# A hybrid encoder layer on eight cores: the order of the weight slots behind and inside the head stage is changed

## Chip, cores and metric

One Trainium2 chip, all eight cores, one launch. The metric is the device time in microseconds of the slowest core. Cores 0 to 3 each own 128 frames of the prompt, core 4 owns the sample, and cores 5 to 7 repeat core 4; every core reads nearly all of the weights for itself.

## The reference

```python
mod = jax.nn.silu(c) @ ada_w + ada_b
shift, scale, gate = jnp.split(mod, 3, axis=-1)
h = rms_norm(x, norm_w) * (1 + scale[:, None, :]) + shift[:, None, :]
z = h @ w_in                                   # 2048 x 12304
(qkv_a, gate_a, b_a, a_a, q_b, k_b, v_b, gate_b, m_a, m_b) = jnp.split(z, _split_points(), axis=-1)
o_a, new_buf, s_new = gdn_branch(qkv_a, gate_a, b_a, a_a, conv_buf, s0, ...)   # conv, gated delta rule, 8 heads
q = rms_norm(q_b, q_norm_w); k = rms_norm(k_b, k_norm_w)                       # per head
o_b = band_attention(q, k_all, v_all, q_pos, k_pos, rel_bias) * jax.nn.silu(gate_b)
merged = jax.nn.sigmoid(m_a) * (o_a @ w_proj_a) + jax.nn.sigmoid(m_b) * (o_b @ w_proj_b)
y = x + gate[:, None, :] * (merged @ w_out)
```

The width is 2048, with 8 heads of 128 in each branch. There are 512 prompt frames, and 32 sample frames behind 256 cached ones. Everything is float32. The outputs are y, the last three rows ahead of the convolution, the delta rule's state and the new k and v rows.

## The kernel before

**Stages.** The kernel is written by hand with semaphores; no scheduler moves anything. A first stage computes two thirds of `mod` (the scale and shift) from `ada_w` and the normalised, turned `x` into `H` (each value as two fp32r numbers, `Hh` and `Hl`, whose sum is the fp32 value). Behind it the program is a list of 576 weight *slots* (`weight_slots`), each one 128x512 tile of a weight matrix, 256 KB. All engines walk this one list in the same order. A slot is loaded by SyncE (`load`) into one of six landing places (ten behind the last key or value slot, `LAND_IN`), in the order of the list; a load waits until the slot that held its place before is split or, for a gate slot, used. ScalarE then writes the slot's high half (`split_hi`, L520, into `whi` or a free part of `Oh` or `H`), VectorE or GpSimd its low half (`split_lo`, L527; which of them is counted out by `POOL_SHARE`: 9 of 12 to GpSimd in the heads, 7 of 12 up to the window's end, 2 of 12 behind it), and TensorE does three matmuls for high by high, high by low and low by high (`three`, L1802). `split_ends` says how many slots the split runs ahead of TensorE: 3 in the heads, 2 in the key and value stage, 5 in the tail.

**Kinds of slots.** A `unit` slot belongs to one of the 8 delta-rule heads: four each for k, v and q. Those of k and v run over all 512 frames (12 matmuls, L1826), those of q over the core's own frames (L1821, L1823). An `own` slot is one sixteenth of a block of 512 columns of `z` for the core's own frames (3 matmuls): 14 such blocks give the gates, the merge gates and the queries of branch B. A `kv` slot does four times three matmuls, for the keys and values of all 512 frames, in banks 0 to 3. A `gate` slot is a tile of the last third of `ada_w`: it isn't split but read in fp32, with `cz` (the vector silu(c), 32 columns wide) as the stationary side, so it takes a strip of 32 columns of the array (`gate_slot`, L1797; strip `k % 4`). `proj_a`, `proj_b` and `out` slots are tiles of the three last weights.

**Places.** Each quarter of a wide slot and each narrow slot counts as one *place*, and every other step of every engine is tied to a place: within a head by the table `STEP`, in the attention of branch B by `BAND` (from the end of the key block, `K_AT`, and of the value block, `V_AT`), and otherwise by `end_of`. On each engine such a step runs in order behind what stands at that place. So a change of the list moves all of it.

**Order of the list.** 8 heads with 12 unit slots and 20 own slots each (blocks 0 to 9); own blocks 10 and 11 alone; then the key and value blocks `kv` 0 to 3 with two own slots (blocks 12, 13), two gate slots, or one or two `proj_a` slots between their slots; then the rest of `proj_a`, `proj_b` block by block, and `out`. In `kv` 1 runs the score part of the attention of heads 0 to 3, in `kv` 2 its value part, in `kv` 3 the score part of heads 4 to 7, and over the rest of `proj_a` and the start of `proj_b` its value part.

**The gate's row.** A gate block c sums its 16 slots in bank `NAT`, then VectorE copies the bank to `mrow` (`gate_row`, L1149), TensorE multiplies it by a matrix of ones, which spreads the sum to all 128 rows (`gate_spread`, L1713), and VectorE adds `ada_b` (`gate_add`, L1157). The next block waits for that addition. Own blocks 12 and 13 and `proj_a` 0 to 2 use the same bank.

**The merge.** Behind each block j of `proj_b` VectorE makes the merged values (`merge`, L1173 and L1174), TensorE turns them (`merged_turn`), ScalarE and VectorE write their two halves into `H` (`merged_high`, `merged_low`), and `out` reads them.

Of the kernel before, what the change touches and what calls it, by code (L numbers as in the profile page):

```python
# [54 lines left out]
def weight_slots():  # L55
# [74 lines left out]
for at, (what, b, *_) in enumerate(SLOTS):  # L130
# [5 lines left out]
    count = 8 if at > WINDOW_END else 6 if what == "unit" or (what == "own" and b < 12) else 4  # L136
# [22 lines left out]
def low_turns():  # L159

    turns, counts, credit = [], {"lo_dve": 0, "lo_pool": 0}, 0
    for n in range(len(SLOTS)):
# [3 lines left out]
        credit += POOL_SHARE[(n >= AT["own", 10, 0]) + (n > WINDOW_END)]  # L166
# [57 lines left out]
IDENT, UPPER, BLOCK, PAIR, LEVEL2, ROWS_A, ROWS_B, STACK_A, STACK_B = 0, 1, 2, 3, 4, 7, 8, 9, 10  # L224
# [4 lines left out]
def constants():  # L229
# [7 lines left out]
    out[PAIR] = -1.0 * ((r % CH // 2 == c % CH // 2) & (r % CH > c % CH))  # L237
# [40 lines left out]
def hybrid_layer(nc, io):  # L278
    ctx = ExitStack()
    with ctx:  # L280
# [41 lines left out]
        ones = sb("ones", [P, P])  # L322
# [580 lines left out]
        def _(dve):  # L903
# [256 lines left out]
            def merge_a(j):  # L1160

                def go():
                    dve.wait_ge(s["used"], LAST_SLOT["proj_a", j] + 1)
                    dve.wait_ge(s["own_free"], 10)
                    stt(sig[:, j, :], sig[:, j, :], 1.0, bank(PROJ_A_BANK[j]), ALU.add, ALU.mult).then_inc(s["mrg_a"], 1)
                return go

            def merge(j):
                def go():
# [26 lines left out]
            steps += [(end_of("gate", c), gate_row(c)) for c in range(4)] + [(end_of("gate", c) + 4, gate_add(c)) for c in range(4)]  # L1196
# [775 lines left out]
```

## Time and profile before

| what | us |
|---|---|
| median of three runs | 1091.99 |
| lowest and highest run | 1083.27, 1096.28 |
| profiled execution, device time | 1089.98 |
| its span, core 0 (the slowest) | 1088.2 |
| spans of the other cores | 1073.0 to 1084.5 |

A row of the page or of a view is of core 0 in the profiled execution, with times from the span's start. The device time is 1.8 us longer than the span. PE is TensorE's matmuls, PEld its weight loads, DVE VectorE, ACT ScalarE, POOL GpSimd, SPq SyncE's queue. A PE that is busy isn't PE at its peak: matmuls overlap in the records, so work is counted here by the distance from one matmul's start to the next. The stages of rows 2 below are one head; own blocks 10 and 11; `kv` 0, 1, 2 and 3; the rest of `proj_a` with `proj_b`; and `out`.

### The profile page before, as it was taken

The page shows a single profiled execution, that of the slowest core. Times are in us where ns is not written, and L with a number is a line of the kernel's source. Part 1 is how long each engine was busy: PE and PEld are TensorE (multiplying, and loading weights), DVE is VectorE, ACT ScalarE, POOL GpSimd, SP SyncE. Part 2 cuts the span into 40 slices and gives each one's busy share as a digit, 9 for nine tenths or more (in the row PEclk, how much of TensorE's full clock was granted, in tenths as well). Part 3 has the DMA queues.
Part 4 walks back from the last instruction along what each step waited for, and adds up shares of the span by engine and source line. Part 5 has one row for each costly group of instructions (what it writes and reads, how often), then busy time and mean ns, then how long its engine had stood idle before and what let it go on. Part 6 is the DMA issues. An engine that isn't in the chain of part 4 may idle for free.

```text
span 1088.2 us, 17346 instructions; the slowest of 8 cores (1073.0 to 1088.2 us)
## 1 busy us (share of the span) xinstructions
PE 969.8 (89%) x6584; PEld 683.1 (63%) x6584; DVE 507.7 (47%) x931; ACT 451.8 (42%) x975; POOL 547.6 (50%) x513
## 2 busy tenths in 40 slices
PE   2586866999999999999999999999999997998877
PEld 0131133768787787878787866886555555777644
DVE  1012245464635455455546484346202118448866
ACT  1231123545455454545454555443312113446654
POOL 2002235675757676757676687567312128542212
PEclk9989868999999999999999999999999998999999
DMA  9899942555656555655556477567764665678996
GB/s 242 257 313 276 315 134 63 141 160 135 167 139 166 134 153 134 163 138 144 154 128 173 124 207 222 162 192 210 205 182 151 179 194 156 158 220 218 291 268 221
DMA packets 137605, 200.99 MB, mean 185 GB/s; under 512 B 11293, under 2 KB 63766, under 8 KB 136884
## 3 DMA queue, kind: packets, MB, share of 16 engines
q1 hardware_dynamic: 129024, 184.59, 59.9%
q10 hardware_dynamic: 8052, 14.66, 4.3%
q0 software_dynamic: 448, 0.65, 0.5%
q8 instruction: 52, 0.85, 0.3%
q14 instruction: 29, 0.24, 0.1%
HBM read 197.20 MB, written 2.66 MB: 184 GB/s over the span
## 4 chain that ended last, share of the span: by engine, by line
PE 64%; DMA 16%; DVE 7%; POOL 6%; issue 4%; ACT 2%; SPq 1%; ACTq 0%; POOLq 0%; DVEq 0%
PE ps L1802 26%; PE ps L1826 16%; DMA wide_raw<-in_ada_w 9%; PE ps L1546 3%; POOL wlo L527 3%; PE ps L1787 3%; PE ps L1488 3%; PE ps L1797 2%; DMA raw<-in_w_in 2%; PE ps L1821 2%; DVE wlo L527 2%; DMA raw<-in_w_out 2%; PE ps L1617 1%; DVE H L527 1%; PE ps L1604 1%
## 5 line engine op out<-in xcount | busy, mean ns | idle before, releaser
L527 POOL TENSOR_TENSOR wlo<-raw,whi 128x512 fp32r<-128x512 f32 x213 | 292.0, 1381 | 261.8 <-ACT whi L520 261.2
L1802 PE MATMUL ps<-whi,H 128*128 128x512 f32 x892 | 326.6, 414 | 20.6 <-POOL wlo L527 9.1
L520 ACT ACTIVATE whi<-raw 128x512 fp32r<-128x512 f32 x340 | 208.9, 632 | 243.9 <-DMA raw<-in_w_in 124.1
L1802 PEld LDWEIGHTS ps<-whi,H 128*128 128x128 f32 x892 | 169.0, 190 | 90.8 <-issue 24.8
L527 DVE TENSOR_TENSOR wlo<-raw,whi 128x512 fp32r<-128x512 f32 x127 | 109.6, 868 | 186.6 <-ACT whi L520 186.1
L1802 PE MATMUL ps<-wlo,H 128*128 128x512 f32 x446 | 176.1, 395 | 0.0
L1826 PE MATMUL ps<-H,whi 128*128 128x512 f32 x352 | 119.6, 422 | 0.0
L1787 PE MATMUL ps<-wide_raw,cz 128*32 128x512 f32 x256 | 72.5, 744 | 46.6 <-DMA wide_raw<-in_ada_w 45.3
L527 POOL TENSOR_TENSOR Ol<-raw,Oh 128x512 fp32r<-128x512 f32 x69 | 93.3, 1361 | 40.8 <-ACT Oh L520 40.6
L1802 PEld LDWEIGHTS ps<-wlo,H 128*128 128x128 f32 x446 | 85.1, 191 | 12.2 <-issue 0.5
L1456 POOL TENSOR_TENSOR H<-xT,H 128x512 fp32r<-128x512 f32 x16 | 23.2, 1468 | 123.4 <-ACT H L819 123.4
L520 ACT ACTIVATE Oh<-raw 128x512 fp32r<-128x512 f32 x96 | 59.1, 634 | 33.8 <-PE ps L1826 20.1
L1826 PE MATMUL ps<-H,wlo 128*128 128x512 f32 x176 | 71.4, 406 | 0.0
L1826 PEld LDWEIGHTS ps<-H,whi 128*128 128x128 f32 x352 | 62.9, 195 | 12.0
L1787 PEld LDWEIGHTS ps<-wide_raw,cz 128*32 128x32 f32 x256 | 10.3, 119 | 89.3 <-DMA wide_raw<-in_ada_w 79.3
L1802 PE MATMUL ps<-Oh,H 128*128 128x512 f32 x132 | 54.2, 424 | 0.4 <-POOL Ol L527 0.3
L1826 PE MATMUL ps<-H,Oh 128*128 128x512 f32 x160 | 53.6, 416 | 0.0
L1009 DVE TENSOR_TENSOR Vn<-U,ps 64x128 f32<-64x128 f32 x64 | 18.2, 285 | 55.1 <-PE ps L1604 54.9
L1797 PE MATMUL ps<-raw,cz 128*32 128x512 f32 x128 | 36.7, 604 | 4.1 <-DVE kB L1157 4.1
L1017 DVE SCALAR_TENSOR_TENSOR St<-St,glb,ps 128x128 f32<-128x128 f32 x64 | 22.1, 345 | 38.1 <-PE ps L1617 37.8
L1826 PEld LDWEIGHTS ps<-H,wlo 128*128 128x128 f32 x176 | 34.1, 194 | 7.9
L527 DVE TENSOR_TENSOR Ol<-raw,Oh 128x512 fp32r<-128x512 f32 x27 | 27.5, 1019 | 12.0 <-ACT Oh L520 11.8
(300 smaller groups left out, 1565.0 us busy)
## 6 DMA issues: line engine op xcount, KB each, us to landing
raw<-in_w_in SPq DMA_DIRECT2D x384, 256.0 KB, 3.4
wide_raw<-in_ada_w SPq DMA_DIRECT2D x64, 512.0 KB, 9.8
raw<-in_ada_w SPq DMA_DIRECT2D x64, 256.0 KB, 3.4
raw<-in_w_out SPq DMA_DIRECT2D x40, 256.0 KB, 7.4
raw<-in_w_proj_a SPq DMA_DIRECT2D x24, 256.0 KB, 4.9
raw<-in_w_proj_b SPq DMA_DIRECT2D x20, 256.0 KB, 4.9
sig<-in_x ACTq DMA_DIRECT2D x4, 1024.0 KB, 11.7
gA<-in_w_out SPq DMA_DIRECT2D x12, 256.0 KB, 7.8
```

The lines of the kernel that those rows point to most:

```text
L520: act.activation(by_block(part(n, 0)), by_block(landing(n)), ACT.Copy).then_inc(s["hi"], 1)
L527: eng.tensor_tensor(by_block(part(n, 1)), by_block(landing(n)), by_block(part(n, 0)).bitcast(F32), ALU.subtract).then_inc(s[sem], 1)
L1009: dve.tensor_tensor(Vn[r, n % 2, :], U[r, n // 2, :], ps[r, STA, 0:P], ALU.subtract).then_inc(s["vn"], 1)
L1017: stt(S, S, glb[:, n % 2, h, t:t + 1], ps[:, STA, P:2 * P], ALU.mult, ALU.add).then_inc(s["ss_new"], 1)
L1456: pool.tensor_tensor(Hl[:, k, :], xT[:, k, :], Hh[:, k, :].bitcast(F32), ALU.subtract).then_inc(s["h_lo"], 1)
L1488: return pe.transpose(out, in_, eye[0:k, 0:k])
L1546: ins = mm(ps[o * CH:(o + 1) * CH, NAT + t // 2, at + i * CH:at + (i + 1) * CH], left[r, t, :], right(r, t), start=True, stop=True)
L1787: ins = mm(ps[32 * j:32 * j + 32, 2 * (c % 2) + half, :], cz[:, k, :], wide_raw[:, m % ADA_RING, half * SLOT:(half + 1) * SLOT], start=k = ...
L1797: mm(ps[32 * j:32 * j + 32, NAT, :], cz[:, k, :], landing(n), start=k < 4, stop=k >= KT - 4).then_inc(s["used"], 1)
L1802: ins = mm(out, x, part(n, low), start=first and m == 0, stop=final and m == 2)
L1821: mm(ps[:, ui % 2, 0:2 * Q_COLS].rearrange("p (a n) -> p a n", a=2), part(n, 0)[:, w], H[:, k, :, cols], start=k == 0, stop=k == KT - 1, s ...
L1826: ins = mm(ps[:, ui % 2, :], part(n, low)[:, w], x[:, k, :], start=k == 0 and m == 0, stop=k == KT - 1 and m == 2)
```

## The change

The head stage takes 24 own slots for each head in place of 20, the four more in the third unit (q), so own blocks 0 to 11 lie in the heads and a head has 60 places in place of 56. Own blocks 12 and 13 stand alone behind the heads, where 10 and 11 stood, in banks 2 and 3. In `kv` 0 to 2 the 64 gate slots stand in groups of four behind every third slot; `kv` 3 has two `proj_a` slots behind each of its 16 slots, so two are left behind the window in place of 16. All four gate blocks sum in one bank, each with its own row: `cz` has the vector at column 3 of 35, and block c reads 32 columns from 3 - c. One copy of the bank to `mrow` follows. The rows are spread behind the window, in the first part of `proj_b`: VectorE copies a column of a constant into `pick`, TensorE multiplies, VectorE adds, four times. `proj_b` does heads 0 to 3 of all four blocks first and then heads 4 to 7, in four banks, and the merged values are turned in `LEV` and `NAT`.

```diff
-    fill = [slot for b in range(10) for slot in block("own", b)]
+    fill = [slot for b in range(12) for slot in block("own", b)]
     for h in range(HEADS):
-        slots += mixed([("unit", h, u, c) for u in range(3) for c in range(4)], fill, [2] * 8 + [1] * 4)
-    slots += block("own", 10) + block("own", 11)
-    fill = block("own", 12) + block("own", 13)
-    for c in range(4):
-        fill += block("gate", c)
+        slots += mixed([("unit", h, u, c) for u in range(3) for c in range(4)], fill, [2] * 12)
+    slots += block("own", 12) + block("own", 13)
+    fill = [slot for c in range(4) for slot in block("gate", c)]
     for j in range(4):
         fill += block("proj_a", j, HEADS)
-    counts = [2] * 52 + [1] * 8 + [0] * 4
...
+    counts = [0, 4, 0] * 16 + [2] * 16
     slots += mixed([slot for b in range(4) for slot in block("kv", b)], fill, counts) + fill
-    for kind, count in (("proj_b", HEADS), ("out", KT)):
+    for half in (0, 4):
         for j in range(4):
-            slots += block(kind, j, count)
+            slots += block("proj_b", j, HEADS)[half:half + 4]
+    for j in range(4):
+        slots += block("out", j)
...
-        while end < len(SLOTS) and end <= n + LEAD[PLACES[n]] and PART_BEFORE[end] < n:
+        while end < len(SLOTS) and sum(SPLIT[n + 1:end + 1]) <= LEAD[PLACES[n]] and PART_BEFORE[end] < n and (LAND_BEFORE[end] < n or SPLIT[LAND_BEFORE[end]]):
...
-            def gate_row(c):
-                def go():
-                    dve.wait_ge(s["used"], LAST_SLOT["gate", c] + 1)
+            def gate_rows():
+                dve.wait_ge(s["used"], LAST_SLOT["gate", 3] + 1)
+                dve.tensor_copy(mrow[:, :], bank(NAT)).then_inc(s["gate_row"], 1)
+
+            def gate_pick(c):
+                def go():
                     if c:
                         dve.wait_ge(s["gate_ps"], c)
-                    dve.tensor_copy(mrow[:, :], ps[:, NAT, :]).then_inc(s["gate_row"], 1)
+                    dve.tensor_copy(pick[:, :], con[:, PICK, c:c + 1].to_broadcast([P, P])).then_inc(s["gate_pick"], 1)
                 return go
...
-            steps += [(end_of("gate", c), gate_row(c)) for c in range(4)] + [(end_of("gate", c) + 4, gate_add(c)) for c in range(4)]
+            steps.append((end_of("gate", 3), gate_rows))
+            steps += [(SPREAD + 5 * c, gate_pick(c)) for c in range(4)] + [(SPREAD + 5 * c + 3, gate_add(c)) for c in range(4)]
...
-                    pe.wait_ge(s["gate_row"], c + 1)
-                    mm(bank(NAT), ones[:, :], mrow[:, :], start=True, stop=True).then_inc(s["gate_ps"], 1)
-                return go
-            steps += [(end_of("gate", c) + 3, gate_spread(c)) for c in range(4)]
+                    pe.wait_ge(s["gate_pick"], c + 1)
+                    if c:
+                        pe.wait_ge(s["gate_sb"], c)
+                    else:
+                        pe.wait_ge(s["mrg_a"], 4)
+                    mm(bank(NAT), pick[:, :], mrow[:, :], start=True, stop=True).then_inc(s["gate_ps"], 1)
+                return go
+            steps += [(SPREAD + 5 * c + 1, gate_spread(c)) for c in range(4)]
...
                 if k == 0 and c == 0:
-                    pe.wait_ge(s["own_free"], 14)
-                if k == 0 and c:
-                    pe.wait_ge(s["gate_sb"], c)
+                    pe.wait_ge(s["u_sb"], HEADS)
                 j = k % 4
-                mm(ps[32 * j:32 * j + 32, NAT, :], cz[:, k, :], landing(n), start=k < 4, stop=k >= KT - 4).then_inc(s["used"], 1)
+                mm(ps[32 * j:32 * j + 32, NAT, :], cz[:, k, 3 - c:35 - c], landing(n), start=c == 0 and k < 4, stop=c == 3 and k >= KT - 4,
+                   skip_group_check=True).then_inc(s["used"], 1)
```

TensorE's row in the third unit of head 0, before, from the last row of a q slot (`H,Ol`, 132 columns) over one own slot (the three of 128x512) to a step of the head's own chain (L1546) and the next q slot:

```order
L1823 MATMUL ps<-H,Ol 128x132
L1802 MATMUL ps<-Oh,H 128x512
L1802 MATMUL ps<-Ol,H 128x512
L1802 MATMUL ps<-Oh,H 128x512
L1546 MATMUL ps<-Sm,Mn 64x64 x8
L1546 MATMUL ps<-con,Sm 64x64 x8
L1821 MATMUL ps<-H,whi 128x264
```

And after the change at the same place:

```order
L1830 MATMUL ps<-H,wlo 128x132
L1809 MATMUL ps<-whi,H 128x512
L1809 MATMUL ps<-wlo,H 128x512
L1809 MATMUL ps<-whi,H 128x512
L1546 MATMUL ps<-X,Tm 64x64 x8
L1809 MATMUL ps<-whi,H 128x512
L1809 MATMUL ps<-wlo,H 128x512
L1809 MATMUL ps<-whi,H 128x512
L1828 MATMUL ps<-H,whi 128x264
```

A second own slot stands between two q slots, behind a step of the chain.

TensorE's row in the value block `kv` 1, before, with one gate group (`raw,cz`) between two quarters of a `kv` slot (`whi,H` and `wlo,H`):

```order
L1802 MATMUL ps<-whi,H 128x512 x2
L1802 MATMUL ps<-wlo,H 128x512
L1802 MATMUL ps<-whi,H 128x512
L1797 MATMUL ps<-raw,cz 32x512 [waits own_free,landed1]
L1797 MATMUL ps<-raw,cz 32x512 [waits landed2]
L1802 MATMUL ps<-whi,H 128x512 [waits lo_dve]
L1802 MATMUL ps<-wlo,H 128x512
L1802 MATMUL ps<-whi,H 128x512 x2
```

And in the same block after the change:

```order
L1809 MATMUL ps<-whi,H 128x512
L1803 MATMUL ps<-raw,cz 32x512 [waits landed3]
L1803 MATMUL ps<-raw,cz 32x512 [waits landed4]
L1803 MATMUL ps<-raw,cz 32x512 [waits landed5]
L1803 MATMUL ps<-raw,cz 32x512 [waits landed0]
L1809 MATMUL ps<-whi,H 128x512 [waits lo_pool]
L1809 MATMUL ps<-wlo,H 128x512
L1809 MATMUL ps<-whi,H 128x512 x2
```

The gate slots of a group of four follow one another, with a `kv` slot on either side. In the whole program the gate slots stand in 35 groups before (27 of two or three, 8 of one, each with something else on TensorE between it and the next) and in 20 after (13 of four, 2 of three, 1 of two, 4 of one), since some steps of the chains fall inside a group.

TensorE's row at the start of `proj_b`, before, with the first two slots (`Oh` and `Ol` are the attention's output, three matmuls a slot) and a turn of one attention head's output (`o_b`) behind them:

```order
L1802 MATMUL ps<-whi,Oh 128x512 [waits kv_free_dve,o_lo,kv_free_act,lo_dve]
L1802 MATMUL ps<-wlo,Oh 128x512
L1802 MATMUL ps<-whi,Ol 128x512
L1802 MATMUL ps<-whi,Oh 128x512 [waits o_lo,lo_pool]
L1802 MATMUL ps<-wlo,Oh 128x512
L1802 MATMUL ps<-whi,Ol 128x512
L1488 MATMUL ps<-con,o_b 128x128 [waits o_lo,p_max,on_b]
```

And after:

```order
L1809 MATMUL ps<-whi,Oh 128x512 [waits kv_free_dve,o_lo,kv_free_act,lo_pool]
L1809 MATMUL ps<-wlo,Oh 128x512
L1809 MATMUL ps<-whi,Ol 128x512
L1717 MATMUL ps<-mrow,pick 128x512 [waits mrg_a,gate_pick]
L1809 MATMUL ps<-whi,Oh 128x512 [waits o_lo,lo_dve]
L1809 MATMUL ps<-wlo,Oh 128x512
L1809 MATMUL ps<-whi,Ol 128x512
```

Behind the first slot now stands the first spread of a gate row (`mrow,pick`), which waits for the last `proj_a` block's merge (`mrg_a`) and for VectorE's copy (`gate_pick`); three more follow, five places apart.

## Rows read from the trace of the kernel before

**Rows 1.** The page, busy time of each engine, its share of the span.

```profile
PE 969.8 (89%) x6584; PEld 683.1 (63%) x6584; DVE 507.7 (47%) x931; ACT 451.8 (42%) x975; POOL 547.6 (50%) x513
```

**Rows 2.** Windows, whole core, by stage; the first row names the columns.

```profile
core 0: us, PE busy (x) PEld busy (x) DVE busy (x) ACT busy (x) POOL busy (x), PEclk, DMA share, GB/s
344.30:402.40 58.10, 58.10 (x570) 46.12 (x563) 30.20 (x69) 29.41 (x73) 40.58 (x41) 1.00 0.56 148
634.70:673.60 38.90, 34.24 (x356) 23.82 (x349) 27.02 (x46) 23.82 (x53) 31.43 (x26) 1.00 0.79 226
673.60:744.20 70.60, 70.58 (x323) 57.32 (x323) 27.72 (x41) 31.23 (x55) 40.60 (x33) 1.00 0.63 175
744.20:820.10 75.90, 69.92 (x287) 40.98 (x287) 27.20 (x49) 18.18 (x36) 29.83 (x33) 1.00 0.71 211
820.10:901.70 81.60, 74.14 (x312) 44.00 (x313) 12.63 (x25) 14.89 (x28) 17.59 (x15) 1.00 0.58 172
901.70:970.80 69.10, 66.00 (x270) 50.82 (x271) 37.40 (x55) 26.39 (x49) 43.84 (x42) 0.95 0.58 159
970.80:1020.30 49.50, 43.79 (x209) 34.70 (x208) 42.29 (x60) 32.32 (x61) 17.34 (x11) 0.97 0.88 248
1020.30:1083.70 63.40, 50.91 (x197) 35.70 (x195) 44.56 (x62) 37.01 (x63) 14.19 (x10) 0.97 0.91 267
```

**Rows 3.** The chain of waits in order of time: start us, us, what.

```profile
702.48 39.93 PE ps L1802 x176
```

**Rows 4.** Timeline of PE, matmuls with 32 columns: start us, us, engine, line, count.

```profile
40.87 1.92 PE L1787 MATMUL ps<-wide_raw,cz 128*32 128x512 f32 x16
...
793.47 1.06 PE L1797 MATMUL ps<-raw,cz 128*32 128x512 f32 x6
...
801.53 0.39 PE L1802 MATMUL ps<-whi,H 128*128 128x512 f32 x1
801.85 1.05 PE L1797 MATMUL ps<-raw,cz 128*32 128x512 f32 x4
802.83 0.50 PE L1802 MATMUL ps<-whi,H 128*128 128x512 f32 x1
...
830.42 1.04 PE L1797 MATMUL ps<-raw,cz 128*32 128x512 f32 x2
```

**Rows 5.** PE's waits in 674 to 902 us: total us, times, longest us.

```profile
PE ps L1802 <- DVE kB L1065: 4.1, 1, 4.1
PE ps L1797 <- DVE kB L1157: 4.1, 3, 2.3
PE ps L1802 <- POOL wlo L527: 3.3, 4, 1.1
PE ps L1802 <- DVE vB L1065: 1.4, 1, 1.4
```

**Rows 6.** Timeline of POOL, the third unit of one head and behind it.

```profile
391.46 4.29 POOL L527 TENSOR_TENSOR wlo<-raw,whi 128x512 fp32r<-128x512 f32 x3 [0.85 <-ACT whi L520]
...
396.96 4.49 POOL L527 TENSOR_TENSOR wlo<-raw,whi 128x512 fp32r<-128x512 f32 x3
...
413.15 1.09 POOL L1324 TENSOR_TENSOR kbg<-k_nat,stk 128x512 f32<-128x512 f32 x1
```

**Rows 7.** All instructions of L527: duration in ns, min/median/max.

```profile
L527 POOL TENSOR_TENSOR wlo<-raw,whi x213: 1261/1294/1903, 140.4 to 1078.5; 128x512 fp32r<-128x512 f32 x107
L527 DVE TENSOR_TENSOR wlo<-raw,whi x127: 675/693/1774, 139.4 to 1078.1; 128x512 fp32r<-128x512 f32 x127
```

**Rows 8.** Timeline: a gate spread, its addition, a small DVE step, splits in the tail.

```profile
822.88 1.02 PE L1713 MATMUL ps<-mrow,ones 128*128 128x512 f32 x2
...
823.94 0.69 DVE L1157 TENSOR_TENSOR kB<-ps,kB 128x512 f32<-128x512 f32 x1 [3.42 <-PE ps L1713]
...
832.08 0.29 DVE L1131 TENSOR_TENSOR Ol<-ps,Oh 128x128 fp32r<-128x128 f32 x1 [0.40 <-ACT Oh L741]
...
976.59 5.16 DVE L527 TENSOR_TENSOR wlo<-raw,whi 128x512 fp32r<-128x512 f32 x3
```

More of the change, by code:

```diff
@@ L135 @@
         continue
-    count = 8 if at > WINDOW_END else 6 if what == "unit" or (what == "own" and b < 12) else 4
+    count = 8 if at > WINDOW_END else 6 if what == "unit" or what == "own" else 4
     turn = sum(SPLIT[:at]) % count
@@ L165, in low_turns @@
             continue
-        credit += POOL_SHARE[(n >= AT["own", 10, 0]) + (n > WINDOW_END)]
+        credit += POOL_SHARE[(n >= AT["own", 12, 0]) + (n > WINDOW_END)]
         sem = "lo_pool" if credit >= 12 else "lo_dve"
@@ L236, in constants @@
     out[BLOCK] = same
-    out[PAIR] = -1.0 * ((r % CH // 2 == c % CH // 2) & (r % CH > c % CH))
+    out[PICK] = r % 32 == c
     out[ROWS_A] = (r < CH) & (c >= 0)
@@ L321, in hybrid_layer @@
         mrow = sb("mrow", [P, SLOT])
-        ones = sb("ones", [P, P])
+        pick = sb("pick", [P, P])
         rows = sb("rows", [P, 2, P])
@@ L652, in go @@
                 def go():
-                    z = ps[:, 2 + b % 2 if b < 12 else NAT, :]
+                    z = ps[:, 2 + b % 2, :]
                     act.wait_ge(s["used"], LAST_SLOT["own", b] + 1)
@@ L1164, in go @@
                     dve.wait_ge(s["own_free"], 10)
[L1165 removed]
+                    stt(sig[:, j, :], sig[:, j, :], 1.0, bank(NAT), ALU.add, ALU.mult).then_inc(s["mrg_a"], 1)
                 return go
@@ L1832, in own @@
                     pe.wait_ge(s["ada_row"], 8)
-                if k == 0 and 2 <= b < 12:
+                if k == 0 and b >= 2:
                     pe.wait_ge(s["own_free"], b - 1)
-                if k == 0 and b == 12:
-                    pe.wait_ge(s["u_sb"], HEADS)
-                if k == 0 and b == 13:
-                    pe.wait_ge(s["own_free"], 13)
                 if b == 0:
                     pe.wait_ge(s["h_lo"], k + 1)
-                three(ps[:, 2 + b % 2 if b < 12 else NAT, :], Hh[:, k, OWN], Hl[:, k, OWN], n, k == 0, k == KT - 1).then_inc(s["used"], 1)
+                three(ps[:, 2 + b % 2, :], Hh[:, k, OWN], Hl[:, k, OWN], n, k == 0, k == KT - 1).then_inc(s["used"], 1)
             def kv(n, b, k, t):
@@ L1857, in proj_a @@
                 if k == 0 and j == 0:
-                    pe.wait_ge(s["gate_sb"], 4)
-                if k == 0 and j in (1, 2):
+                    pe.wait_ge(s["gate_row"], 1)
+                if k == 0 and j:
                     pe.wait_ge(s["mrg_a"], j)
-                if k == 0 and j == 3:
-                    pe.wait_ge(s["kv_free_act"], 4)
-                    pe.wait_ge(s["kv_free_dve"], 4)
                 if j == 0:
                     pe.wait_ge(s["o_lo"], k + 1)
-                three(bank(PROJ_A_BANK[j]), Oh[:, k, :], Ol[:, k, :], n, k == 0, k == HEADS - 1).then_inc(s["used"], 1)
+                three(bank(NAT), Oh[:, k, :], Ol[:, k, :], n, k == 0, k == HEADS - 1).then_inc(s["used"], 1)
             def proj_b(n, j, k):
@@ L1871, in proj_b @@
                     pe.wait_ge(s["kv_free_dve"], 4)
-                if k == 0 and j >= 2:
-                    pe.wait_ge(s["mrg"], j - 1)
                 if j == 0:
                     pe.wait_ge(s["o_lo"], HEADS + k + 1)
-                three(bank(PROJ_BANK[j % 2]), Oh[:, HEADS + k, :], Ol[:, HEADS + k, :], n, k == 0, k == HEADS - 1).then_inc(s["used"], 1)
+                three(bank(PROJ_BANK[j]), Oh[:, HEADS + k, :], Ol[:, HEADS + k, :], n, k == 0, k == HEADS - 1).then_inc(s["used"], 1)
             def out(n, j, k):
```

32 lines of the change are left out of this document (16 added, 16 removed).

## The prediction

> **What bounds the kernel now.** I read the page first: TensorE is busy for 89% of the span, GpSimd 50%, VectorE 47%, ScalarE 42% [rows 1]. So the matmuls are the first thing to count, and then what stands between them. The windows by stage [rows 2] show where that is. In a head TensorE is busy for all of its 58.1 us, with GpSimd at 40.6 and the DMA engines at a share of 0.56. Own blocks 10 and 11, alone, take 38.9 us. The three stages of `kv` 0 to 2 take 70.6, 75.9 and 81.6 us, `kv` 3 takes 69.1, the projections 49.5 with VectorE at 42.3 and DMA at 0.88, and `out` 63.4 with DMA at 0.91. The eight heads are bound by TensorE, the last two stages by transfers and splits together, and the stages between by TensorE with waits.
>
> The price of a matmul comes from the chain of waits, which has 176 of them in 39.93 us without a pause [rows 3]: 0.227 us each. So an own, `proj` or `out` slot (three) is 0.68 us and a `kv` slot (twelve) 2.72 us. Own blocks 10 and 11 hold 32 x 0.68 = 21.8 us of work in 38.9 us: they wait for their loads and splits.
>
> **Heads, +24 us.** Each gets four more own slots: 4 x 0.68 = 2.7 us, and 0.3 for the handovers between the two kinds of slot, so 8 x 3.0 = 24. This takes TensorE as the bound. Beside it, three of the four new low halves go to GpSimd. In the third unit it makes them back to back, three in 4.29 us and three in 4.49 [rows 6], 1.43 to 1.50 each where most take 1.29 [rows 7]; if it set the pace there, a head would cost 3 x 1.50 = 4.5 and all of them 36. I stay near TensorE's end, because the stretch also gets four more places of the chains' steps, which give GpSimd time, and because it has 17 us free in a head [rows 2]. Bounds: 22 and 36.
>
> **Own blocks 12 and 13 alone, 0 us.** They stand where 10 and 11 stood, with the same splits and ring of six places; the steps of head 7 beside them move by four places. Bounds: -3 and +3.
>
> **`kv` 0 to 2, -44 us.** They take 228.1 us now. Own blocks 12 and 13 leave: 32 x 0.68 = 21.8. A gate group goes from the last matmul ahead of it at 801.53 to the next one at 802.83 [rows 4], less 0.23 for that matmul: 1.07. A slot makes two records, and a group of one, two or three slots takes the same, 1.04, 1.05 and 1.06 us, with each on a strip of its own; sixteen records of the first stage, eight matmuls on four strips, take 1.92 us, so four side by side take one turn as well [rows 4]. So the groups count and not the slots: from 35 to 20, 15 x 1.07 = 16.1 us. Three of the four spreads leave for the tail, 3 x 1.02 [rows 8] = 3.1. The waits for their additions, 4.1 us [rows 5], go too: one copy of the bank is left, which `proj_a` waits for two key slots later. Half of the 3.3 us in which TensorE waited for GpSimd's splits goes, 1.6, since the gate slots' neighbours have fewer splits to make.
>
> Against it: at a block's start TensorE waits for the banks of the block before, 4.1 us once and 1.4 once [rows 5]; now nothing stands between two blocks in two of three cases. I take 1.5 at each of three, 1.0 less than now. Head 7's last states fall on gate places that are shorter than an own slot: +1.5. And seven slots, 1.84 MB, are wanted in 3 x 2.72 + 1.07 = 9.2 us, 199 GB/s, where the stages now move 172 to 211: +2.2 for late loads. Sum: -21.8 - 16.1 - 3.1 - 4.1 - 1.6 - 1.0 + 1.5 + 2.2 = -44.0. Bounds: -52, and -34, if groups of four were dearer and the waits stayed.
>
> **`kv` 3, +11 us.** It gets 14 more `proj_a` slots, 14 x 0.68 = 9.5. GpSimd gets 7 of 12 of their splits, 8 x 1.29 = 10.5 us of work in about as much new time, in a stage where it is already busy for 43.8 of 69.1 us with the scores' masks and squares: +2.5 for waits. The fourth spread leaves, -1.0. Bounds: 8.5 and 19.
>
> **Tail ahead of `out`, -3 us.** The 14 slots are gone: -9.5. Four spreads come in: 4 x 1.02 = +4.1. For each, VectorE copies a column to `pick` and adds. The copy isn't in the trace; its nearest row is a 128x128 step at 0.29 us, and it can't be under nothing or over the 0.69 of a 128x512 one [rows 8], so 0.2 to 2.8 us for four; I take 1.2, with 2.8 for the additions. The spread waits for the copy and the next copy for the spread, and behind them on VectorE stand the splits for `proj_b`; it is busy for 42.3 of 49.5 us [rows 2]. Of these 4 us half shows: +2. The first spread also waits for the last `proj_a` block's merge, with `proj_b` behind it. The halves of `proj_b` keep as many slots beside the attention's value part as before (four of them, sixteen, and the two of `proj_a`), so its chain is covered as now, and the merges come every four slots in place of eight: both 0. Bounds: -9.5 and +8, if every spread waits behind a split of 1.7 us (three in 5.16 [rows 8]) twice.
>
> **`out`, -3 us.** Nothing in it changes. But 14 loads, 3.7 MB, move from a part at a DMA share of 0.88 to one at 0.58 [rows 2], and ten places can be full when `out` starts. At 267 GB/s 3.7 MB are 14 us; the tail's time is set by splits and turns as well, so I take a fifth. Bounds: -7 and +2.
>
> **Sum.** +24 + 0 - 44 + 11 - 3 - 3 = -15 us. The profiled execution took 1089.98 us (span 1088.2), so 1075 by its own time; the median of the runs lies 2 us above it, and I predict 1077.
>
> **Rivals.** *The splitters set the pace of the heads.* The low half reads two tiles in SBUF on either engine. In the trace VectorE's takes 0.69 us in the median and up to 1.77, GpSimd's 1.29 and up to 1.90 [rows 7], so they slow one another at times. If in the third unit one always waits for the other, four more slots cost 3 x 1.29 + 0.69 = 4.6 us, 37 for all heads, 13 more than above: 1090. Against it, TensorE has no idle time in a head, and GpSimd's mean there is 70%. The Trainium skill (SBUF — State Buffer, "Who interferes with whom") says that a VectorE instruction with two SBUF inputs and a GpSimd one that reads SBUF hold a shared port one after the other; by that rule the time would be the 1090 of this rival. The trace's longest values agree, its medians don't.
>
> *The backlog isn't worked off* (the slower side). GpSimd's two scalings of k, 1.09 us each (one in rows 6), stand at place 66 of a head, which was place 10 of the next head and is now place 6, right behind the fuller third unit. If the new 4.5 us and these 2.2 both reach TensorE, a head costs 6.7, 54 in all, 30 more than above: 1107. It decides from 24 + 15 = 39 us for eight heads, 4.9 a head: above that the kernel is slower. For it speaks the back to back row of GpSimd; against it, that the next head's first slots are wide (2.72 us each) and need one split.
>
> *The middle and the tail run freely.* If the -52 of the middle and the -7 of `out` come, the kernel takes 1065, and with the -9.5 of the tail 1058. For it: DMA at 0.88 and 0.91 in the last stages; against: VectorE's load there.
>
> *The groups don't fuse.* If a fourth strip takes a turn of its own, 13 groups of four cost 13 x 1.0 more: 1090. The row at 40.87 speaks against it.
>
> **How the numbers follow.** I give my forecast 0.43, the free run 0.20, the splitters 0.17, the backlog 0.13, no fusing 0.07. The terms' bounds, taken together as independent, make 1066 to 1098; with the rivals I go from 1058 to 1100, which leaves out the backlog's full price and little else. A measurement of this kernel can tell about 1% from no change. Below 1081 lie three quarters of the forecast and all of the free run, 0.52; above 1103 the backlog and a little, 0.14; 0.34 lies between.
>
> **What would show it.** In the windows by stage: a head at 61 us (62.7 with the splitters as bound, 64.8 with the backlog); own blocks 12 and 13 at 39; `kv` 0 to 2 together at 184; `kv` 3 at 80; then 46 and 60. A group of four at 1.05 us in the timeline. No wait of TensorE for a gate addition in the middle. Wrong would be a wait for GpSimd's splits in the heads, a wait of over 2 us at each spread, or `out` as long as now.

## The result, and the profile after

The changed kernel takes 1127.43 us (median of four runs, 1122.07 to 1133.52), the kernel before 1090.28 beside it: ratio 1.0345, 95% interval 1.0258 to 1.0432. It is slower by 37 us. The forecast was 15 us faster, with a range that ended at 1100. In two of the executions of the experiments below, one of e3 (1179.55 us) and one of e7 (1146.31), the cores of one die ran at a lower granted clock; they are left out.

The windows by stage of the changed kernel, core 0 (its span is 1117.4 us; the slowest core took 1122.7), in the same eight kinds of stretch as [rows 2]; after head 0 of 81.5 us come heads 1 to 7 (two are shown), the own blocks alone, `kv` 0, 1, 2 and 3, the tail and `out`:

```profile
core 0: us, PE busy (x) PEld busy (x) DVE busy (x) ACT busy (x) POOL busy (x), PEclk, DMA share, GB/s
147.40:228.90 81.50, 64.90 (x390) 48.07 (x389) 48.51 (x67) 35.71 (x81) 54.27 (x47) 0.87 0.41 108
228.90:291.50 62.60, 61.45 (x581) 48.14 (x573) 33.90 (x69) 31.49 (x76) 44.89 (x42) 1.00 0.57 151
...
354.80:418.30 63.50, 61.74 (x580) 48.21 (x575) 31.56 (x69) 31.21 (x76) 45.01 (x44) 1.00 0.57 154
...
671.20:713.30 42.10, 31.79 (x307) 23.35 (x299) 25.97 (x42) 23.54 (x51) 29.09 (x24) 0.98 0.72 210
713.30:780.20 66.90, 59.34 (x261) 41.50 (x262) 13.44 (x27) 11.78 (x23) 14.44 (x14) 0.93 0.48 142
780.20:852.30 72.10, 62.58 (x270) 43.01 (x270) 23.70 (x44) 16.71 (x34) 29.32 (x32) 0.93 0.56 168
852.30:922.50 70.20, 59.91 (x285) 43.50 (x285) 10.86 (x21) 15.46 (x28) 18.76 (x17) 0.96 0.55 180
922.50:1006.20 83.70, 76.05 (x310) 58.50 (x310) 39.81 (x59) 32.70 (x61) 53.10 (x48) 0.95 0.59 161
1006.20:1052.10 45.90, 37.36 (x175) 28.27 (x176) 36.49 (x57) 26.17 (x51) 14.41 (x10) 0.93 0.75 223
1052.10:1113.00 60.90, 50.10 (x197) 36.05 (x195) 44.67 (x62) 35.03 (x61) 12.66 (x9) 0.97 0.85 261
```

Against core 0 before, whose stages are in [rows 2] or were cut the same way:

| stretch | before | after | measured | predicted |
|---|---|---|---|---|
| eight heads | 482.9 | 523.8 | +40.9 | +24 |
| own blocks alone | 38.9 | 42.1 | +3.2 | 0 |
| `kv` 0 to 2 | 228.1 | 209.2 | -18.9 | -44 |
| `kv` 3 | 69.1 | 83.7 | +14.6 | +11 |
| tail before `out` | 49.5 | 45.9 | -3.6 | -3 |
| `out` | 63.4 | 60.9 | -2.5 | -3 |
| ahead of the heads | 151.8 | 147.4 | -4.4 | 0 |

These sum to +29.3 us, the difference of the two spans (29.2). Two terms are far off, the heads by 17 us and `kv` 0 to 2 by 25.

In a head TensorE was busy for all of 58.1 us; in the second one shown it is now busy for 61.7 of 63.5. Over heads 1 to 7 its busy time grows by 3.6 us a head, and it idles for 1.5. In `kv` 0 to 2 it idles for 27.4 of 209.2 us (13.5 of 228.1 before), and the granted clock, 1.00 before, is 0.93, 0.93 and 0.96. TensorE's waits from 713.3 to 922.5 us:

```profile
PE ps L1809 <- DVE kB L1062: 13.0, 2, 6.7
PE ps L1809 <- ACT eN L661: 5.9, 1, 5.9
PE ps L1488 <- POOL kB L1390: 4.9, 1, 4.9
PE ps L1684 <- ACT shared L732: 3.6, 1, 3.6
PE ps L1662 <- ACT qT L717: 3.2, 2, 2.9
```

With four smaller rows (1.2 and 0.3 of them for splits) they are 33.3 us. But the 5.9 us for L661 end with the first matmul of `kv` 0, so they lie in the stage before, the own blocks alone:

```profile
713.30 0.77 PE L1809 MATMUL ps<-whi,H 128*128 128x512 f32 x1 [5.93 <-ACT eN L661]
```

That leaves 27.4 us in `kv` 0 to 2. Before they were 13.3, the four rows of [rows 5] and one of 0.4 us. The waits for the gate additions, 4.1 us, are gone, as forecast. What grew is the wait for the copies of a finished block's banks (L1062, VectorE's), 13.5 us at three block ends in place of 5.6. What is new are 11.7 us for steps of the attention: L732 and L717 are ScalarE's, L1390 is GpSimd's. One of the block ends, the end of `kv` 0, on ScalarE, VectorE and TensorE:

```profile
772.31 0.63 ACT L517 ACTIVATE whi<-raw 128x512 fp32r<-128x512 f32 x1 [4.44 <-DMA raw<-in_w_in]
775.55 0.63 ACT L517 ACTIVATE whi<-raw 128x512 fp32r<-128x512 f32 x1 [2.61 <-DMA raw<-in_w_in]
777.52 0.63 ACT L517 ACTIVATE whi<-raw 128x512 fp32r<-128x512 f32 x1 [1.34 <-DMA raw<-in_w_in]
...
778.05 1.05 ACT L675 COPY kB<-ps 128x512 f32<-128x512 f32 x2
```
```profile
772.97 0.69 DVE L524 TENSOR_TENSOR wlo<-raw,whi 128x512 fp32r<-128x512 f32 x1 [2.08 <-ACT whi L517]
...
778.18 0.69 DVE L524 TENSOR_TENSOR wlo<-raw,whi 128x512 fp32r<-128x512 f32 x1 [4.52 <-ACT whi L517]
778.79 1.28 DVE L1062 COPY kB<-ps 128x512 f32<-128x512 f32 x2
```
```profile
780.22 0.77 PE L1809 MATMUL ps<-whi,H 128*128 128x512 f32 x1 [6.28 <-DVE kB L1062]
780.78 0.63 PE L1809 MATMUL ps<-wlo,H 128*128 128x512 f32 x1
```

TensorE ended the block at 773.94, and the copies could have started then. But ScalarE first makes two more splits, each as its load lands, at 775.5 and 777.5 (one at 772.3 came before), and only then copies; VectorE's copies stand behind the low half of the last of them, at 778.2. That last split is for the slot `kv` 1, 2, six slots behind `kv` 1, 0 in the list: the diff's new rule for how far splits run ahead counts split slots alone, so two key slots ahead reach across a group of four gate slots. Six slots ahead is a landing place that has just been used. In SyncE's list of loads its transfer is issued at 773.7, when the low half of `kv` 1, 0 (from 772.97, 0.69 us) had freed the place, three microseconds behind the load before it.

At the end of `kv` 2, with 6.7 us the longest wait, the copies also stand behind splits, but here the group of four has a part in it, which e4 tests. It holds four of the six landing places until it is used (911.8 to 912.8). SyncE issues the loads of the next two `proj_a` slots at 912.85, TensorE ends the block at 915.8, and the loads land at 919.2:

```profile
912.85 0.80 SPq L496 DMA_DIRECT2D raw<-in_w_proj_a  x2
919.20 1.15 ACT L517 ACTIVATE whi<-raw 128x512 fp32r<-128x512 f32 x2 [6.04 <-DMA raw<-in_w_proj_a]
920.26 1.05 ACT L675 COPY kB<-ps 128x512 f32<-128x512 f32 x2
922.50 0.76 PE L1809 MATMUL ps<-whi,H 128*128 128x512 f32 x1 [6.72 <-DVE kB L1062]
```

The groups themselves are as cheap as forecast: eight records of four gate slots take 1.06 us together.

```profile
767.20 1.06 PE L1803 MATMUL ps<-raw,cz 128*32 128x512 f32 x8
```

### The profile page after: what moved, and what is told of

It reads as the page before. It is cut to its first block, busy times and chain, and to the rows that moved or that the text cites. A ratio compares the mean times of both kernels' runs of the same rounds, so it can differ in the third digit from the quotient of the medians.

```text
span 1122.7 us, 17338 instructions; the slowest of 8 cores (1108.2 to 1122.7 us)
## 1 busy us (share of the span) xinstructions
PE 969.6 (86%) x6584; PEld 688.1 (61%) x6584; DVE 500.0 (45%) x920; ACT 446.8 (40%) x975; POOL 563.6 (50%) x524
## 4 chain that ended last, share of the span: by engine, by line
PE 48%; DMA 19%; DVE 11%; POOL 11%; ACT 5%; issue 5%; SPq 1%; ACTq 0%; POOLq 0%; DVEq 0%
PE ps L1809 21%; PE ps L1833 12%; DMA wide_raw<-in_ada_w 9%; DMA raw<-in_w_in 7%; POOL wlo L524 6%; PE ps L1795 2%; PE ps L1546 2%; PE ps L1488 2%; ACT whi L517 2%; DVE wlo L524 2%; PE ps L1803 2%; DMA raw<-in_w_out 1%; POOL Ol L524 1%; PE ps L1604 1%; SPq L496 1%
## 5 line engine op out<-in xcount | busy, mean ns | idle before, releaser
L1809 PE MATMUL ps<-whi,H 128*128 128x512 f32 x812 | 300.7, 422 | 31.3 <-DVE kB L1062 10.8
L1833 PE MATMUL ps<-H,whi 128*128 128x512 f32 x512 | 173.6, 420 | 0.0
L524 POOL TENSOR_TENSOR Ol<-raw,Oh 128x512 fp32r<-128x512 f32 x79 | 106.9, 1362 | 67.0 <-ACT Oh L517 66.8
L1833 PE MATMUL ps<-H,wlo 128*128 128x512 f32 x256 | 102.3, 400 | 0.0
L1833 PEld LDWEIGHTS ps<-H,whi 128*128 128x128 f32 x512 | 89.0, 193 | 15.9
L1809 PEld LDWEIGHTS ps<-wlo,H 128*128 128x128 f32 x406 | 79.7, 196 | 13.4 <-issue 1.2
L1809 PE MATMUL ps<-Oh,H 128*128 128x512 f32 x212 | 82.2, 421 | 0.4 <-POOL Ol L524 0.4
L517 ACT ACTIVATE Oh<-raw 128x512 fp32r<-128x512 f32 x106 | 63.4, 634 | 5.3 <-DMA raw<-in_w_in 4.5
L1833 PEld LDWEIGHTS ps<-H,wlo 128*128 128x128 f32 x256 | 49.0, 191 | 11.2
L1809 PEld LDWEIGHTS ps<-Oh,H 128*128 128x128 f32 x212 | 40.1, 189 | 9.5 <-POOL Ol L524 1.2
L1809 PE MATMUL ps<-Ol,H 128*128 128x512 f32 x106 | 41.8, 394 | 0.0
L1828 PE MATMUL ps<-H,whi 128*128 128x264 f32 x128 | 35.4, 352 | 1.1 <-POOL wlo L524 1.1
```

Of the source, the lines that this page charges most:

```text
L517: act.activation(by_block(part(n, 0)), by_block(landing(n)), ACT.Copy).then_inc(s["hi"], 1)
L524: eng.tensor_tensor(by_block(part(n, 1)), by_block(landing(n)), by_block(part(n, 0)).bitcast(F32), ALU.subtract).then_inc(s[sem], 1)
L1809: ins = mm(out, x, part(n, low), start=first and m == 0, stop=final and m == 2)
L1828: mm(ps[:, ui % 2, 0:2 * Q_COLS].rearrange("p (a n) -> p a n", a=2), part(n, 0)[:, w], H[:, k, :, cols], start=k == 0, stop=k == KT - 1, s ...
L1833: ins = mm(ps[:, ui % 2, :], part(n, low)[:, w], x[:, k, :], start=k == 0 and m == 0, stop=k == KT - 1 and m == 2)
```

## The experiments

All are edits of the kernel before or of the changed one. Each ratio is to the kernel before, in runs on the same chip. e1 to e4 ran on one chip and e5 to e8 on another, so between the two groups ratios are compared and not times. Stages are those of core 0.

**e1, the heads alone.** The kernel before with

```diff
-    fill = [slot for b in range(10) for slot in block("own", b)]
+    fill = [slot for b in range(12) for slot in block("own", b)]
...
-        slots += mixed([("unit", h, u, c) for u in range(3) for c in range(4)], fill, [2] * 8 + [1] * 4)
+        slots += mixed([("unit", h, u, c) for u in range(3) for c in range(4)], fill, [2] * 12)
...
-    counts = [2] * 52 + [1] * 8 + [0] * 4
+    counts = [0] * 16 + [2] * 36 + [1] * 8 + [0] * 4
```

and own blocks 12 and 13 alone, in banks 2 and 3.

> The kernel before with the head part of the change alone: 24 own slots a head, own blocks 12 and 13 alone behind the heads, and the first key block without any fill between its slots; gates, window and tail as before. Theory A (the heads cost what the trace of the changed kernel shows, 62.6 to 63.9 us each, some 5.2 more, and own blocks alone 3 more): heads +42, own +3, kv 0 -22 for its 32 own slots, so 23 us over the kernel before, ratio 1.021. Rival B (24 us for all heads, as predicted; the extra of the changed kernel comes from elsewhere): 24 - 22, ratio 1.002. In both kv 1 and 2 stay at 76 and 82 us.

Measured: 1120.47 us, ratio 1.0264 (1.0230 to 1.0297). Heads 526.7, own 38.2, `kv` 0 49.5, `kv` 1 and 2 159.0. Rival B, 1.002, is refuted. Theory A is near, though its 1.021 lies just under the interval: the heads cost 44 us more and the first key block gives 21 back, while the own blocks alone take no longer than before (38.2, 38.9 before), where A had 3 us more. Three quarters of the changed kernel's loss are in this part. The rest of the change, taken as the difference of two ratios, adds 0.8%, which isn't clear of the noise, as the two intervals overlap.

**e2, the copies ahead of the splits.**

```diff
-            steps += [(end_of("kv", b), kv_evac(b)) for b in range(4)]
+            steps += [(end_of("kv", b) - 1, kv_evac(b)) for b in range(4)]
```

This is VectorE's line; ScalarE's has the same edit.

> The changed kernel with the copies of the key and value banks one place earlier, so ahead of the splits that go out with the next slot, on ScalarE and VectorE. Theory A (TensorE waits 6.3 and 6.7 us at two block boundaries because the copies are queued behind the split of a slot whose load has not landed): both fall to 1.5 to 2 us, the half clock behind them goes, kv 0 to 2 fall from 209 to 196, the total by 10 to 14 us (ratio to the changed kernel 0.989). Rival B (the loads are what is late, the copies only show it): the wait comes back within the next slots as a wait for splits, kv 0 to 2 stay above 205.

Measured: 1130.05 us, ratio 1.0356 (1.0283 to 1.0430), no gain. The waits at block ends fell from 13.5 us to 9.1 (3.7, 0.5 and, at the end of `kv` 2, 4.9), not to the 1.5 to 2 each that A expected, while the wait for `shared` rose from 3.6 to 5.5 and those for `eN` and L1390 hardly changed. The costliest rows:

```profile
PE ps L1809 <- ACT eN L661: 6.0, 1, 6.0
PE ps L1684 <- ACT shared L732: 5.5, 1, 5.5
PE ps L1488 <- POOL kB L1390: 5.3, 1, 5.3
PE ps L1809 <- DVE kB L1062: 4.9, 1, 4.9
PE ps L1809 <- ACT kB L675: 3.7, 1, 3.7
```

`kv` 0 to 2 took 204.9 us (209.2), with 23.5 of them idle (27.4), just at the 205 that B named. So one split less ahead of the copies takes off 4 us of idle time: ScalarE's copies at the end of `kv` 0 now stand behind the split before that, whose load is late as well (TensorE ends the block at 784.7, the split starts at 786.7), and the other waits stay.

**e3, the old rule for the lead.**

```diff
-        while end < len(SLOTS) and sum(SPLIT[n + 1:end + 1]) <= LEAD[PLACES[n]] and PART_BEFORE[end] < n and (LAND_BEFORE[end] < n or SPLIT[LAND_BEFORE[end]]):
+        while end < len(SLOTS) and end <= n + LEAD[PLACES[n]] and PART_BEFORE[end] < n and (LAND_BEFORE[end] < n or SPLIT[LAND_BEFORE[end]]):
```

> The changed kernel with the kernel before's rule for how far the splits run ahead: two slots of the list, gate slots counted, in place of two split slots. Theory A (the in-order queues of ScalarE, VectorE and GpSimd hold steps behind splits that wait for late loads, at the block ends, at own block 13, and in the attention's steps: 33 us of TensorE's waits in kv 0 to 2): most of these waits go, kv 0 to 2 fall from 209 to about 185, the total by 20 us. Rival B (a split queued later is late itself, once per group of four: 0.63 us on ScalarE and 0.69 to 1.29 on the other engine behind it): 16 groups x 1 us, so the total stays within 5 us of the changed kernel.

Measured: 1111.16 us (median of three), ratio 1.0195 (1.0144 to 1.0245), against 1.0345 (1.0258 to 1.0432) for the changed kernel. `kv` 0 to 2:

```profile
712.70:774.20 61.50, 56.81 (x262) 39.75 (x262) 13.36 (x28) 11.51 (x22) 14.41 (x14) 1.00 0.57 160
774.20:842.40 68.20, 59.16 (x270) 40.99 (x270) 23.22 (x45) 17.74 (x36) 30.80 (x33) 0.97 0.65 190
842.40:908.50 66.10, 59.17 (x285) 42.21 (x285) 11.14 (x21) 15.78 (x29) 19.53 (x17) 0.97 0.57 179
```

195.8 us, 13.4 less, where A said 24 and B nearly nothing. Half of the 13.4 is idle time (20.7 us, 27.4 in the changed kernel), the other half is the busy time of the same matmuls (175.1, 181.8), with the granted clock at 1.00, 0.97 and 0.97. At the end of `kv` 0 ScalarE now copies first, right behind the block's last matmul, and splits later, and TensorE waits 1.5 us in place of 6.3:

```profile
772.76 0.58 ACT L675 COPY kB<-ps 128x512 f32<-128x512 f32 x1 [3.55 <-PE ps L1809]
...
776.25 1.15 ACT L517 ACTIVATE whi<-raw 128x512 fp32r<-128x512 f32 x2 [0.71 <-ACT csT L752]
```

What A missed is that the shorter lead brings waits of its own, for the splits (670 to 925 us):

```profile
PE ps L1809 <- POOL wlo L524: 9.1, 5, 5.8
PE ps L1809 <- DVE wlo L524: 7.0, 3, 5.2
```

So B has a part too. The one of 5.2 us is for a low half of `kv` 1, 4 that VectorE made from 792.2, though the high half was there at 787.0: VectorE was in the attention's steps. The one of 5.8 stands at the end of `kv` 2. The copies end there within 0.1 us of that split, and both stand behind splits whose loads SyncE issued at 899.6, right behind a gate group, and which began at 905.2. So the old lead doesn't mend that end (6.7 us in the changed kernel).

**e4, the gate slots in pairs, with the new lead.**

```diff
-    counts = [0, 4, 0] * 16 + [2] * 16
+    counts = [2, 2, 0] * 16 + [2] * 16
```

> The changed kernel with the 64 gate slots in groups of two behind two of three key slots ([2, 2, 0]) in place of groups of four ([0, 4, 0]); the one bank and all the rest stay. Theory A (four gate slots hold four of six landing places, so the loads behind them are late): 32 groups in place of 16 cost 16 x 1.0 us, but at least 25 us of waits and half clock go; kv 0 to 2 about 200, the total 5 to 10 us less. Rival B (grouping is only worth the number of groups): kv 0 to 2 225, the total 16 us more than the changed kernel.

Measured: 1139.72 us, ratio 1.0435 (1.0392 to 1.0478). `kv` 0 to 2 took 220.8 us, of which TensorE idles for 20.8 (27.4) and is busy for 200.0 (181.8): the 16 more groups cost 18 us, near 16 x 1.07 = 17 for that many groups. Theory A, by which at least 25 us of waits go, is refuted: most stay with pairs (5.9 us at own block 13, 5.1 for `qT`, 4.3 for L1390), and a new one of 3.4 us for ScalarE's `o_nat` comes. But the waits at block ends fall from 13.5 to 5.1; at the end of `kv` 2, where the loads of the first `proj_a` slots are now issued at 923.9, 6.5 us ahead of the block's end and not 2.9, from 6.7 to 1.9:

```profile
923.87 0.91 SPq L496 DMA_DIRECT2D raw<-in_w_proj_a  x2
929.00 1.24 ACT L517 ACTIVATE whi<-raw 128x512 fp32r<-128x512 f32 x2 [1.63 <-DMA raw<-in_w_proj_a]
```

So the four gates side by side are a cause at that place, but not of most of the waits.

**e5, the head's steps moved with their slots.** e1 with the line below, which moves the steps of all engines behind place 56 by four places and those behind 112 by eight:

```diff
+STEP = {engine: {name: at + 4 * (at >= 56) + 4 * (at >= 112) for name, at in table.items()} for engine, table in STEP.items()}
```

> Run e1 (before, with 24 own slots a head) with the head's own steps behind place 56 moved by four places and those behind 112 by eight, so that each again falls on the same slot of the next head as in the kernel before. Theory A (about 2 of the 5.5 us that a head costs are waits of TensorE for steps of the chain that fall four places too early, among the splits of the fuller third unit): a head falls from 63.4 to about 61.4 us, the total by 16 us against e1. Rival B (the fuller third unit is slow by itself, wherever the steps stand): a head stays at 63 us or over.

Measured: 1113.07 us, ratio 1.0177 (1.0102 to 1.0251), against 1.0264 (1.0230 to 1.0297) for e1. Heads 1 and 7:

```profile
229.60:289.60 60.00, 60.00 (x568) 47.58 (x567) 31.93 (x67) 30.18 (x72) 41.91 (x40) 1.00 0.57 152
...
599.30:660.60 61.30, 61.22 (x575) 48.30 (x574) 32.17 (x69) 31.98 (x77) 44.91 (x44) 1.00 0.58 158
```

The heads took 511.4 us, 15.3 less than in e1, near theory A's 16, and heads 1 to 7 take 61.6 us in the mean (63.2 in e1). 3.7 of the 15.3 lie in head 0, where the granted clock is 0.87 and not 0.84. In heads 1 to 7 the idle time falls from 11.0 to 3.2 us and the busy time by 3.8, which leaves it 3.0 a head above the kernel before. The ratio fell by 0.9%, some 9 us, and the two intervals touch, so the gain is surer by the stages than by the total: the own blocks alone went from 38.2 to 43.0, where head 7's last steps now stand four or eight places further in. What remains of the heads' price is 28.5 us, 3.6 a head.

**e6, the extra own slots in the first unit.** e1 with `[3] * 4 + [2] * 4 + [1] * 4`.

> Run e1 with the four more own slots of each head in its first unit (k, three own slots behind each of its wide slots) in place of the third (q). Own slots, splits and places stay 24, 36 and 60. Theory A (twelve splits in twelve places of the third unit are what makes the extra waits): a head takes 61 to 61.5 us, its matmuls alone, total 14 to 18 us less than e1. Rival B (the price is the matmuls' and the moved steps', wherever the slots stand): 63 us or over.

Measured: 1197.17 us, ratio 1.0938 (1.0865 to 1.1012), far above both theories: heads 1 to 7 took 72.6 to 74.5 us each. TensorE's waits in heads 1 to 6 (240 to 677 us):

```profile
PE ps L1602 <- DVE St L1015: 38.0, 19, 4.6
```

The k unit now ends four places later while its evacuation and convolution keep their places. That they hold up VectorE's queue, with the state updates (L1015) behind them, is the likely reading, not a shown one. Theory A's 61.5 us is refuted; B's "63 us or over" is met only by its letter, since the wait is one that neither theory names.

**e7, all but the heads.** The changed kernel with e3's lead, the kernel before's heads and own blocks, and

```diff
-    counts = [0, 4, 0] * 16 + [2] * 16
+    counts = [2] * 16 + [0, 4] * 16 + [2] * 16
```

> The other half: the changed kernel with the kernel before's heads (20 own slots, own blocks 10 and 11 alone, 12 and 13 between the slots of the first key block) and the lead rule of run e3. The 16 groups of four gate slots stand behind every second slot of kv 1 and 2. Theory A (with own slots beside kv 0, the rest of the change is worth having: kv 1 and 2 hold 32 x 2.80 + 16 x 1.0 = 106 us of work and lose 1 to 2.5 us a group to late loads): heads 483, own 38, kv 0 71, kv 1 and 2 together 130 to 145 (157 before), kv 3 83, tail 46, out 60: 1072 to 1085, ratio to the kernel before 0.98 to 0.995. Rival B (four gates in six landing places stop the loads: over 3 us a group): kv 1 and 2 155 us or more and the total over 1095.

Measured: 1094.04 us (median of nine), ratio 0.9994 (0.9959 to 1.0030). `kv` 1 and 2:

```profile
742.90:818.90 76.00, 65.96 (x286) 42.26 (x285) 26.96 (x46) 18.75 (x38) 32.50 (x34) 0.98 0.69 211
818.90:891.90 73.00, 66.44 (x308) 44.23 (x308) 11.60 (x21) 14.12 (x26) 15.73 (x14) 0.98 0.61 180
```

`kv` 1 and 2 took 149.0 us, between the two theories and 8.5 under the kernel before; `kv` 3 (81.6) took 12.5 more, tail and `out` together 6.2 less. This part is worth nothing as a whole. TensorE waits 15.3 us for splits in `kv` 1 and 2, up to 2.6 at once; that this is the price of the shorter lead and of a fuller ring is argued, not shown.

**e8, less for GpSimd.** e1 with `POOL_SHARE = [8, 7, 2]`.

> Run e1 with GpSimd making 8 of 12 low halves in the heads in place of 9; VectorE makes the rest. Theory A (GpSimd's queue is not what a head waits for): a head stays within 0.5 us of 63.4 and the total within 5 us of e1. Rival B (the splitters set the pace of the heads, the prediction's rival): with 3 of 36 low halves less on GpSimd, 3 x 1.3 us, a head loses 1.5 us or more, the total 12 us or more.

Measured: 1114.91 us, ratio 1.0193 (1.0129 to 1.0257). Its head 6:

```profile
552.30:614.30 62.00, 61.50 (x582) 48.03 (x575) 35.49 (x74) 31.14 (x78) 40.79 (x40) 1.00 0.55 151
```

GpSimd is busy for 2.3 to 4.0 us less of a head (45 in e1). Single heads take 62.0 to 64.7 us (62.4 to 63.6 in e1), but heads 1 to 7 together take 440.9 us where e1 took 442.6: 0.2 less each. By the stages theory A holds for the mean of a head. The ratio is 0.7% under e1's, some 8 us, more than A's 5 and less than B's 12, with intervals that overlap; on core 0, 1.7 us of it lie in heads 1 to 7. GpSimd's splits aren't what sets the time of a head.

## Why the prediction was wrong

**Heads, +24, measured +41 (+44 alone in e1).** The step that failed is "I stay near TensorE's end": the bounds took one more price into account, GpSimd's, and none for the steps of the chain, although these keep their places while the slots behind place 56 move by four and those behind 112 by eight. Two things sit on top of the 24 us. TensorE's busy time grows by 3.6 us in each of heads 1 to 7, where 2.7 and 0.3 were put down; this is the smaller miss, 5 us with head 0. And TensorE idles, which it didn't in heads 1 to 7 before: 10.5 us in them, 1.5 a head, and 1.0 more in head 0. The waits that the trace names in heads 1 to 7 are 4.1 us for ScalarE's `o_nat`, 3.8 for VectorE's `Sm` and `Tm`, and only 1.2 for GpSimd's splits. e5 shows the cause: with the steps back on their old slots most of that goes (2.7 us of waits are left of e1's 9.8), the busy time falls to the 3.0 a head that was forecast, and the heads get 15 us shorter. As e5 moves the steps of all engines at once, it doesn't say which engine's steps matter; that is read from the waits. In the changed kernel such a step falls among the splits of the third unit, on an in-order queue: `o_nat` at 411.20 stood right behind a split of 0.63 us that had itself waited for its load.

```profile
410.55 0.63 ACT L517 ACTIVATE Oh<-raw 128x512 fp32r<-128x512 f32 x1 [0.72 <-DMA raw<-in_w_in]
411.20 0.26 ACT L630 COPY o_nat<-ps 64x128 f32<-64x128 f32 x1
...
411.61 0.46 PE L1604 MATMUL ps<-St,wq 128*128 128x128 f32 x2 [0.79 <-ACT o_nat L630]
```

**The rivals of the heads.** The rival on the slower side had the place, moved steps behind a fuller third unit, and its deciding point of 4.9 us a head was passed (5.1). But its engine was wrong as far as the waits tell: they name ScalarE and VectorE, and no step behind GpSimd's scalings of k. The splitters as bound, the 62.7 us of the other rival, came near the time of a head by coincidence, since e8 takes work from GpSimd and the mean head hardly moves. The port rule of the Trainium skill (SBUF — State Buffer, "Who interferes with whom"), which that rival followed, may hold, but it is no bound here: the median of GpSimd's split is unchanged, 1.29 to 1.30 us.

**Own blocks alone, 0, measured +3.2.** Slightly outside the bounds; in e1, e3, e7 and e8 they take 37.2 to 38.2, so this too belongs to the new lead: the wait for ScalarE's step for own block 13 is 5.9 us (1.9 before for that of block 11, 1.6 in e3), as the step stands behind splits of `kv` 0.

**`kv` 0 to 2, -44, measured -19.** The number of own slots, groups, additions and spreads went as counted, and so did the price of a group, 1.06. By TensorE's busy and idle time (us, core 0):

| `kv` 0 to 2 | total | busy | idle |
|---|---|---|---|
| before | 228.1 | 214.6 | 13.5 |
| forecast (-41 work, -3 waits) | 184.1 | 173.6 | 10.5 |
| changed | 209.2 | 181.8 | 27.4 |
| changed, old lead (e3) | 195.8 | 175.1 | 20.7 |

Of the 25 us that the forecast lacks, 17 are idle time and 8 are busy time. The failed step is the line "Against it". It took 1.5 us at each of three block starts; they cost 6.3, 0.5 and 6.7, 9 us more. It put nothing down for the steps of the attention, which cost 11.7. (Its 2.2 us for late loads don't show as waits for splits, which fell from 3.7 to 1.5 us: a late load shows at the steps queued behind its split.) And it had no term for the granted clock, which falls behind such waits; 6.7 of the 8 us of busy time are gone in e3, with fewer waits and a higher clock. The prediction noted the rise in load rate but never followed the changed rule of `split_ends`, which stands in the diff: what it puts ahead of what in ScalarE's queue. e3 undoes it and gains 13.4 us there. e2 shows that one place less ahead of the copies isn't enough. e4 shows that the size of the groups makes little of the waits, apart from the end of `kv` 2. How much of the remaining late loads is the ring of six places and how much the rate of the DMA engines stays open; gate loads of a smaller size, which would tell, weren't tried. Nor were the two mends, the old lead and the moved steps, tried together, so whether their gains add is open.

**`kv` 3, +11, measured +14.6; tail -3, measured -3.6; `out` -3, measured -2.5.** All three inside their bounds. (For `kv` 3 the forecast has 8 x 1.29 = 10.5, which is 10.3; nothing hangs on it.) The late spreads cost little, but the first waits 3.1 us for the last merge of `proj_a`, which was named as a possibility and not priced:

```profile
PE ps L1717 <- DVE sig L1165: 3.1, 1, 3.1
```

That the groups don't fuse is refuted; that the middle runs freely is too.

Even with both causes mended, 32 own slots cost 28.5 us in the heads (e5) and give 19 to 21 back in the first key block (49.5 and 51.5 against 70.6), so by the stages this part would still lose, and the other half is worth nothing (e7). No version tried beats the kernel before.

## What to carry to other kernels

When a list that drives several in-order engines is changed, ask first what each small step will stand behind after it, and whether that thing waits for a transfer; count the waits this makes before counting the work that moves. A lead that is counted in different units can reach around a whole ring of landing places. A table of steps that was tuned to one grid has to be moved with the grid: that alone was 15 us of the heads here. And when two traces are compared by their waits, a wait at a stage's edge has to be put in the same stage in both.

## What was not expected of the hardware

The waits also cost clock. At the end of `kv` 0 TensorE stood still for 6.3 us; in five of these microseconds the granted clock was 0.66 in the mean (the second column of numbers behind the stretch is PE's busy time, then come the clock and DMA's share and rate) and it was 0.66 again in the next five, where matmuls of 512 columns start 0.43 us apart (780.78, 781.21) and not 0.227 [rows 3]: that is the lower of the two levels, 1.2 GHz in place of 2.4.

```profile
770.00:775.00 5.00, 3.94 (x18) 1.00 0.90 299
775.00:780.00 5.00, 0.00 (x0) 0.66 0.28 82
780.00:785.00 5.00, 4.78 (x17) 0.66 0.37 137
785.00:790.00 5.00, 5.00 (x27) 1.00 0.45 100
```

In e3, with a wait of 1.5 us at that place, the clock stays 1.00 through `kv` 0. In `kv` 0 to 2 as a whole the same matmuls are busy for 181.8 us in the changed kernel and for 175.1 in e3. The Trainium skill (TensorE: Matmul & The Clock Gate, "HAM oscillation — how this bites in real kernels") describes the same for a kernel that waits for a transfer in each turn of its loop: each of these waits is paid again in slow matmuls behind it. The trace agrees: `kv` 1, 0 took 4.5 us where such a slot takes 2.7 to 2.9 later in the block.
